# Empty slots of the expert scatter-add: skipped by a bounds check instead of added to spare rows

### What is the reference?

```python
def moe(h, w_router, b_router, w_gate, w_up, w_down):
    ...
    wts = vals / jnp.sum(vals, axis=-1, keepdims=True)
    combine = jnp.sum(jax.nn.one_hot(idx, N_EXPERTS, dtype=jnp.float32) * wts[..., None], axis=1)
    out = jnp.zeros(hf.shape, jnp.float32)
    for e in range(N_EXPERTS):
        ye = (jax.nn.silu(hf @ w_gate[e]) * (hf @ w_up[e])) @ w_down[e]
        out = out + combine[:, e:e + 1] * ye.astype(jnp.float32)
    return out.astype(h.dtype).reshape(bsz, t_len, d)
...
x = x + gt2 * moe(hf, w_router, b_router, w_gate, w_up, w_down)
y = rmsnorm(x, g_final)
```

### What does the change do?

The indirect additions get a bounds check at the last token's row, so a slot whose number lies beyond it is skipped; `acc_scr` loses its 128 spare rows, and the DMA that zeroes it writes 68 x 8 rows in place of 96 x 7. The numbers of the slots are computed as before.

```diff
-        acc_scr = nc.dram_tensor("acc_scr", (T + CAP, D), F32, kind="Internal").ap()
+        acc_scr = nc.dram_tensor("acc_scr", (T, D), F32, kind="Internal").ap()
...
-            sp.dma_start(acc_scr.rearrange("(t p) d -> p t d", p=96),
-                         zero_row[0:96, :].unsqueeze(1).to_broadcast([96, (T + CAP) // 96, D])).then_inc(y_clear, 16)
+            sp.dma_start(acc_scr.rearrange("(t p) d -> p t d", p=T // 8),
+                         zero_row[0:T // 8, :].unsqueeze(1).to_broadcast([T // 8, 8, D])).then_inc(y_clear, 16)
...
                 g.indirect_dma_start(out=acc_scr, out_offset=bass.IndirectOffsetOnAxis(ap=idx_i[:, e:e + 1], axis=0),
-                                     in_=yb[0:CAP, s, :], in_offset=None, compute_op=ALU.add).then_inc(y_store[s], 16)
+                                     in_=yb[0:CAP, s, :], in_offset=None, bounds_check=T - 1, oob_is_err=False,
+                                     compute_op=ALU.add).then_inc(y_store[s], 16)
```

More of the change, by code:

```diff
@@ L874, in _ @@
                     g.indirect_dma_start(out=acc_scr, out_offset=bass.IndirectOffsetOnAxis(ap=idx_ov[:, :], axis=0),
-                                         in_=yb[0:CAP, 0, :], in_offset=None, compute_op=ALU.add).then_inc(ov_st, 16)
+                                         in_=yb[0:CAP, 0, :], in_offset=None, bounds_check=T - 1, oob_is_err=False,
+                                         compute_op=ALU.add).then_inc(ov_st, 16)
                     pool.wait_ge(ov_st, k * 16 + 16)
```

### Where does the old version spend its time?

The page is one execution under the profiler, slowest core; times in us unless marked ns, Lnnn a source line. Parts: engine busy times, 40 slices in busy tenths (PEclk is TensorE's granted clock), DMA queues, the critical chain, the costliest instruction groups (busy, mean ns, idle before and its releaser), DMA issues. The chain is left out here.

```text
span 995.6 us, 12427 instructions
## 1 busy us (share of the span) xinstructions
PE 861.8 (87%) x5065; PEld 710.9 (71%) x5065; DVE 706.6 (71%) x947; ACT 418.1 (42%) x380; POOL 297.2 (30%) x177
## 2 busy tenths in 40 slices
PE   0689999998999999989999992699999999999830
PEld 0288888898988797889984541578777787777620
DVE  0353999999986896972024546688889887988718
ACT  3352232323246323331201212367677766777703
POOL 3226556655340110243301220104342211451010
PEclk9999999999999999999999995699999999999965
DMA  9886666231220130332464013579999999999843
GB/s 334 254 292 213 244 218 218 80 126 53 76 85 1 43 128 1 118 108 86 153 226 177 22 61 155 173 275 345 332 367 359 341 335 364 370 363 347 306 93 129
DMA packets 69606, 198.37 MB, mean 199 GB/s; under 512 B 7101, under 2 KB 39997, under 8 KB 58269
## 3 DMA queue, kind: packets, MB, share of 16 engines
q1 hardware_dynamic: 64179, 182.13, 50.8%
q0 software_dynamic: 5232, 15.08, 6.4%
q10 hardware_dynamic: 138, 0.37, 0.1%
HBM read 185.34 MB, written 17.00 MB: 203 GB/s over the span
## 5 line engine op out<-in xcount | busy, mean ns | idle before, releaser
L741 POOL TENSOR_TENSOR w_lo<-ring_a,w_hi 128x2048 fp32r<-128x2048 f32 x28 | 131.4, 4696 | 253.6 <-ACT w_hi L933 253.6
L1782 DVE TENSOR_TENSOR slot_c<-ring_a,slot_c 128x2048 fp32r<-128x2048 f32 x72 | 163.6, 2286 | 26.9 <-ACT slot_c L1067 26.7
L1262 PE MATMUL ps<-hm_hi,w_hi 128*128 128x272 f32 x768 | 163.4, 294 | 12.4 <-ACT region_c L967 4.0
L1262 PE MATMUL ps<-hm_lo,w_hi 128*128 128x272 f32 x768 | 159.6, 290 | 0.0
L1262 PE MATMUL ps<-hm_hi,w_lo 128*128 128x272 f32 x768 | 159.4, 290 | 0.0
L1067 ACT ACTIVATE slot_c<-ring_a 128x2048 fp32r<-128x2048 f32 x72 | 137.3, 1916 | 49.1 <-DMA ring_a<-in_w_gate 24.5
L1262 PEld LDWEIGHTS ps<-hm_hi,w_hi 128*128 128x128 f32 x768 | 121.0, 190 | 28.0 <-issue 19.1
L1614 DVE SCALAR_TENSOR_TENSOR ps<-region_b,rt,ps 128x512 f32<-128x512 f32 x208 | 137.6, 743 | 0.0
L1422 PE MATMUL ps<-slot_c,xgt_hi 128*128 128x512 f32 x384 | 127.5, 403 | 2.0 <-issue 1.8
L1262 PEld LDWEIGHTS ps<-hm_lo,w_hi 128*128 128x128 f32 x768 | 122.0, 191 | 0.0
L1262 PEld LDWEIGHTS ps<-hm_hi,w_lo 128*128 128x128 f32 x768 | 121.3, 191 | 0.0
(11 more groups left out here) (326 smaller groups left out, 1331.9 us busy)
## 6 DMA issues: line engine op xcount, KB each, us to landing
ring_a<-in_w_gate SPq DMA_DIRECT2D x32, 1024.0 KB, 8.6
ring_a<-in_w_up SPq DMA_DIRECT2D x32, 1024.0 KB, 8.7
ring_a<-in_w_down SPq DMA_DIRECT2D x32, 1024.0 KB, 6.5
ring_a<-in_w_in SPq DMA_DIRECT2D x24, 1024.0 KB, 6.0
region_c<-in_w_ada SPq DMA_DIRECT2D x19, 1024.0 KB, 5.2
ring_a<-in_w_ada SPq DMA_DIRECT2D x4, 1024.0 KB, 20.3
ring_a<-in_w_conf_o SPq DMA_DIRECT2D x4, 1024.0 KB, 5.4
ring_a<-in_w_lru_o SPq DMA_DIRECT2D x4, 1024.0 KB, 5.2
```

The costliest lines, as they stand in the source:

```text
L741: g.tensor_tensor(w_lo[:, q % 2], raw[split_at[q] % 2], w_hi[:, q % 2].bitcast(F32), ALU.subtract)\
L1262: ins = mm(ps[:, 2 * (n % 2) + h, 0:HALF], w[:, q % 2, k, m * P:(m + 1) * P], x[:, k, h * HALF:(h + 1) * HALF], start=(k == 0 and w is w_h ...
L1782: v.tensor_tensor(lo_slot(n), raw_slot(n), hi_slot(n).bitcast(F32), ALU.subtract).then_inc(unit_lo, 1)
```

### What were the times without the change?

| | |
|---|---|
| time, median of 3 runs | 988.9 us (987.93 to 989.17) |
| the profiled execution | 997.39 us, span 995.6 us |
| mean granted TensorE clock | 0.947 |
| busy: TensorE, VectorE, ScalarE, GpSimd | 87%, 71%, 42%, 30% of the span |
| DMA traffic | 198.37 MB in 69,606 packets |
| of it GpSimd's software queue | 15.08 MB in 5,232 packets, 6.4% of the sixteen engines' span |
| additions into `acc_scr` | 16, the first issued at 671.8 us, the last at 958.7 us |

### Did it help?

Change in run time: +1.6%.

The kernel became slower: 1005.3 us (1004.53 to 1005.89) against 989.0 us before, a ratio of 1.0157 with a 95% interval of 1.0132 to 1.0182. I had forecast 981.5 us. The stage that the prediction spoke of did become shorter; 21 us were lost in a stage that it dismissed in one sentence.

The account below looks back on a forecast made before the run. TensorE, nearly full in the expert stage beside full DMA engines, was to cap the gain at about 13 us. Terms of 6 to 8 us there, 0.5 to 1 at the end and under 1 for clearing gave 981.5 us, range 974.5 to 987.5.

Parts of the forecast that it names:

- the smaller clearing is worth under 1 us: First stage: zeroing fewer rows of the scratch buffer was to bring a gain of under 1 us.
- skipping frees DMA time: Expert stage: skipping 47% of an addition's slots was to free 1.35 us, about 1.1 us net per expert, 14 us over 12 to 13.
- 6 to 8 us in the stage: Expert stage: what was counted to come back of the 14 us, capped by TensorE's own work and hand-over idleness.
- The cap: Expert stage: no more than about 13 us can return, from TensorE's 9.5 us idle and 3.6 us of clock.
- At the end: Kernel end: the last addition, landing 5.9 us after issue, was to lose 0.5 to 1 us with half the rows.
- The rival in the prediction: Expert stage: skipped slots cost as much queue time, nothing returns, worse interleaving ends at 991 us; chance of slower 0.04.

### Why was the prediction wrong, and where it held?

**The step that failed: "the smaller clearing is worth under 1 us".** That step counted bytes, 2,176 KB in place of 2,688 KB, and did not look at the shape. The new clearing writes 68 partitions x 8 rows where 96 x 7 stood. The main cause of the slowdown is this shape: it put the clearing on about four of the sixteen DMA engines, and SyncE's queue stood behind it. With the clearing's new shape as the only change the kernel took 1011.8 us, 19.2 us more than before (ratio 1.0194); with the whole change and the same 544 rows cleared as 32 x 17 it took 985.6 us, ratio 0.9952. While the clearing ran with nothing beside it the DMA share was 0.26 at 98 GB/s for 68 partitions and 0.13 at 54 GB/s for 34; the 32 x 17 clearing landed 15.8 us after its issue, where four engines at 98 GB/s would have needed some 23 us. The Trainium skill, page "DMA: Bandwidth & Descriptors", section "Why a DMA increments its semaphore by 16 and not by 1", gives the rule: the number of engines is the largest up to 16 that divides the slowest dimension on both sides, and the traces agree with its 4 for 68 and 2 for 34; for 32 and 96 it gives 16, where they show only that more than four took part.

**Why a clearing whose rows are first added to some 620 us later stops the kernel.** It stands in SyncE's queue ahead of weight loads. The issue of the 1 MB load right behind it lasted 16.66 us in place of 0.45, and that load landed after 38.3 us in place of 18.5. The loads behind that one were issued 16 us later (from 70.4 us on, against 54.3), and when the first of them ran, the share was 0.86 from 71 to 75 us and then 0.25 at 81 GB/s from 75 to 84 us, which reads as most engines having done their part and the few busy ones not. Why the queue stops issuing while other engines are free, no trace here shows; that it hangs on the clearing does show, for with 34 partitions the same issue lasted 35.4 us. TensorE waited 19.8 us for a conditioning weight in place of 2.1, nothing computed from 75 to 85 us, the granted clock was 0.50 (the lower of its two levels, 1.2 GHz) in the 85 to 95 us stretch after that idleness, and the first addition of the expert stage came 21.0 us later (692.84 against 671.83 us). The kernel with the new shape alone lost 19.2 us in all, so the stages behind gave little or nothing of the delay back.

**What held: that skipping frees DMA time, and how much.** The prediction put the skipped 47% of an addition at 1.35 us of all sixteen engines, and at 1.1 us net of the small packets that stay. The software queue's time fell from 6.4% of 995.6 us to 4.2% of 1003.3 us, 63.7 to 42.1 us, which is 1.35 us per expert, somewhat more than the net figure. An empty slot moves no bytes and keeps its packet: 5,232 packets in both, and with the bounds check alone the packets under 512 B rose by 960, one per empty slot (7,101 to 8,061).

**The term that was mis-sized: 6 to 8 us in the stage.** With the bounds check alone the kernel gained 4.6 us (2.6 to 6.5) and took 986.6 us, so without the clearing's loss the time would have lain inside the forecast's range of 974.5 to 987.5 us, near its upper end. The term was a mean over sixteen engines, but a load is complete only when its last engine is: the load behind the clearing was still not in after 30 us while the DMA share was 0.29. The tokens sit on the low slots and the empty slots at the top. With the same rows and bytes on alternate slots, and the clearing as 32 x 17, the gain was 16.7 us (ratio 0.9831, 0.979 to 0.9873; 0.9952 with the tokens on the low slots), while the same spreading without skipping changed nothing (1.0008). That the place of the empty slots decides is shown. That it does so because a group of engines serves the low slots and keeps all its rows is argued: which engine serves which slot is taken from the page "DMA: Bandwidth & Descriptors" of the Trainium skill, section "The descriptor swizzle", and no trace here has the engines apart. A rival is not tested: alternate slots also mix full and empty rows in the order of the queue, so the additions come less in a burst. Why the gathers, whose rows are also spread by this, show no gain of their own stays open.

**The cap was no cap.** The prediction held that no more than about 13 us could come back, from TensorE's idle time and clock. With nearly all additions skipped the kernel gained 21 us (17 to 25). Of these 3 to 4 us lie behind the last addition; the rest is more than a typical execution has idle, for between 700 and 880 us a second trace of the kernel before shows 4.2 us. Busy time is not work: that stretch held 832 matmul records in 175.75 busy us before and 868 in 180.00 us with nearly all rows skipped, 4.3% more for 2.4% more busy time. And the trace that the cap was read from, at 997.39 us, had twice that idle time; an execution 8 us over the median is a poor base for a term of 7 us.

**At the end**, the prediction gave 0.5 to 1 us to a quicker last landing. From the issue of the last addition to the end of the span four executions without skipping took 36.9 to 37.7 us and four with the bounds check 36.7 to 37.2, so about 0.5 us came, no more than the scatter. With the slots spread as well it was 35.6 us.

**The rival in the prediction**, a queue time unchanged by skipping with an end at 991 us, was not what happened: the queue time fell from 63.7 to 42.1 us of all engines, and the loss came from another line of the diff.

### What carries over to other kernels?

When a diff touches a DMA, price its shape as well as its bytes, and what is queued behind it: here 68 partitions put a transfer on about four engines and held every later load on that queue for 16 us, although nobody needed its data for another 600 us. When work per row is skipped, ask where the skipped rows lie and not only how many there are: interleaving full and empty slots turned a gain of 4.6 us into one of 16.7 us. Before reading single microseconds off a trace, compare its own time with the median.

### What did the runs show of the hardware that was not expected?

The clearing with 34 partitions, on two engines, delayed the first addition by 12.9 us more than the one with 68, on four (705.7 against 692.8 us), although at 54 and 98 GB/s the 2.2 MB differ by some 18 us. The issue of the load behind lasted 18.8 us longer (35.4 against 16.7 us), but the load landed only 13.8 us later (52.1 against 38.3 us after its issue began); what gave 5 us back stays open.

Two kernels whose software queues have the same mean share differed by 10 us of kernel time: 985.6 and 975.95 us at 4.3% and 4.4% of the span, with the tokens on the low slots and on alternate ones.
